# The conditioning vectors of a four-layer decoder trunk, made in pieces between other work on 8 cores

## The diff under test

Ahead of layer 0 only its attention shift and scale are made. The other four vectors of a layer are made in 16 pieces of 512 columns, a piece after every second chunk of that layer's projections; the attention shift and scale of the next layer in 16 pieces of 256 columns inside the MLP. A piece is one load of 16 row blocks into one tile (over the `xs` or the upper `f512` buffers), 16 matmuls whose weight is a column of silu(c) broadcast to 32 columns and which go in turn to four quarters of the partitions of bank P6, a copy, and a store of the four partial rows to `modpart`. Later `_combine` reads the four partial rows of a whole vector and the bias, adds them and stores the vector. The column loads are split in two, one half before each norm. The fences go; `big` gets eight marks instead of one, and the MLP's hidden activations use one mark for each pair of row blocks.

```diff
-        wb = [sb("wb%d" % i, [128, 2048], BF16) for i in range(NW)]
+        wba = sb("wba", [128, NW * 2048], BF16)
+        wb = [_View(wba.t[:, 2048 * i:2048 * (i + 1)], Tok()) for i in range(NW)]
+        wba.k = [w_.k for w_ in wb]
...
-        xt = [_View(big.t[:, 0:4096].bitcast(F32), Tok()), _View(big.t[:, 4096:8192].bitcast(F32), Tok())]
-        xn = [_View(big.t[:, 8192 + 2048 * j_:8192 + 2048 * (j_ + 1)], Tok()) for j_ in range(4)]
-        fz = sb("fz", [128, 1], F32)
-
-        def fence():
-            fw.op("dve", lambda e: e.memset(fz.t[:], 0.0), writes=[fz.k, big.k, xt[0].k, xt[1].k] + [v_.k for v_ in xn])
+        bt = [Tok() for _ in range(8)]
+        big.k = bt
+        xt = [_View(big.t[:, 0:4096].bitcast(F32), bt[0:2]), _View(big.t[:, 4096:8192].bitcast(F32), bt[2:4])]
+        xn = [_View(big.t[:, 8192 + 2048 * j_:8192 + 2048 * (j_ + 1)], bt[4 + j_]) for j_ in range(4)]
         gbcs = [sb("gbc%d" % i, [128, 512], F32) for i in range(2)]
...
-        f512 = [sb("f512_%d" % i, [128, 512], F32) for i in range(8)]
+        f5a = sb("f5a", [128, 8 * 512], F32)
+        f512 = [_View(f5a.t[:, 512 * i:512 * (i + 1)], Tok()) for i in range(8)]
...
-        xs = [sb("xs%d" % i, [128, 512], F32) for i in range(8)]
+        xsa = sb("xsa", [128, 2 * 16 * 129], F32)
+        xs = [_View(xsa.t[:, 512 * i + 16 * (i // 4):512 * (i + 1) + 16 * (i // 4)], Tok()) for i in range(8)]
+        xsk = [x_.k for x_ in xs]
+        vaug = [_View(xsa.t[:, 2064 * i:2064 * (i + 1)].bitcast(BF16), xsk[4 * i:4 * i + 4]) for i in range(2)]
...
-        modk = [Tok() for _ in range(4)]
+        modk = [[Tok() for _ in range(6)] for _ in range(4)]
+        partk = [[Tok() for _ in range(6)] for _ in range(4)]
...
-        def phase_ada(nl):
...
-            for l in range(nl):
-                for eg in range(6):
-                    c0 = eg * 2048
-                    loads = []
-                    for kc in range(KC):
-                        def ld(b, kc=kc):
-                            fw.dma("pool", b.t[:], ada_w[l, kc * 128:(kc + 1) * 128, c0:c0 + 2048], writes=[b.k])
-                        loads.append(ld)
-                    ws = WStream(loads)
-                    for kc in range(KC):
-                        b = ws.get(kc)
-                        for j in range(4):
-                            mm(P[j].t[0:1, :], cb.t[:, kc:kc + 1], b.t[:, j * 512:(j + 1) * 512], kc == 0, kc == KC - 1,
-                               [cb.k, b.k], [P[j].k])
-                    fw.dma("sp", brow.t, ada_b[l:l + 1, c0:c0 + 2048], writes=[brow.k])
-                    for j in range(4):
-                        fw.op("dve", lambda e: e.tensor_tensor(out=mrow.t[:, j * 512:(j + 1) * 512], in0=P[j].t[0:1, :],
-                                                               in1=brow.t[:, j * 512:(j + 1) * 512], op=ALU.add),
-                              reads=[P[j].k, brow.k], writes=[mrow.k])
-                    fw.dma("sp", modrow[l:l + 1, c0:c0 + 2048], mrow.t, reads=[mrow.k], writes=[modk[l]])
...
+        adas = sb("adas", [128, 512], F32)
+        adsum = sb("adsum", [128, 96], F32)
+        ccol = small
+        cb = sb("cb", [128, 16], BF16)
+        fw.dma("sp", ccol.t[:, 0:16], c_in.rearrange("(kc p) -> p kc", p=128), writes=[ccol.k], allow_slow_non_contiguous=True)
+        fw.op("act", lambda e: e.activation(out=cb.t[:], in_=ccol.t[:, 0:16], func=AF.Silu), reads=[ccol.k], writes=[cb.k])
+
+        class AdaStream:
+
+            def __init__(self, jobs, tiles, n, lead=1):
+                self.jobs = []
+                for l, eg in jobs:
+                    for c0 in range(0, 2048, n):
+                        self.jobs.append((l, eg, c0))
+                self.tiles, self.n, self.lead = tiles, n, lead
+                self.loaded = 0
+                self.done = 0
+                self.combos = []
+
+            def _load(self):
+                l, eg, c0 = self.jobs[self.loaded]
+                t = self.tiles[self.loaded % len(self.tiles)]
+                n = self.n
+                col = eg * 2048 + c0
+                fw.dma("pool", t.t.rearrange("p (kc n) -> p kc n", kc=16),
+                       ada_w[l].rearrange("(kc p) n -> p kc n", p=128)[:, :, col:col + n], writes=[t.k])
+                self.loaded += 1
+
+            def step(self):
+                while self.combos:
+                    self._combine(*self.combos.pop(0))
+                if self.done >= len(self.jobs):
+                    return
+                if self.loaded == self.done:
+                    self._load()
+                    if self.lead:
+                        return
+                l, eg, c0 = self.jobs[self.done]
+                t = self.tiles[self.done % len(self.tiles)]
+                n = self.n
+                tv = t.t.rearrange("p (kc n) -> p kc n", kc=16)
+                for kc in range(16):
+                    cg = kc % 4
+                    mm(P[6].t[32 * cg:32 * cg + 32, 0:n], cb.t[:, kc:kc + 1].to_broadcast([128, 32]), tv[:, kc, :], kc < 4, kc >= 12,
+                       [cb.k, t.k], [P[6].k])
+                fw.op("dve", lambda e: e.tensor_copy(out=adas.t[:, 0:n], in_=P[6].t[:, 0:n]), reads=[P[6].k], writes=[adas.k])
+                col = eg * 2048 + c0
+                fw.dma("sp", modpart[l, :, col:col + n], adas.t[0:128:32, 0:n], reads=[adas.k], writes=[partk[l][eg]])
+                self.done += 1
+                if c0 + n == 2048:
+                    self.combos.append((l, eg))
+                if self.loaded < len(self.jobs):
+                    self._load()
+
+            def _combine(self, l, eg):
+                c0 = eg * 2048
+                pv = adsum.t[:, 0:64].rearrange("p (a n) -> p a n", a=4)
+                fw.dma("sp", pv, modpart[l, :, c0:c0 + 2048].rearrange("a (p n) -> p a n", p=128), reads=[partk[l][eg]], writes=[adsum.k])
+                fw.dma("sp", adsum.t[:, 64:80], ada_b[l, c0:c0 + 2048].rearrange("(p n) -> p n", p=128), writes=[adsum.k])
+                ao = adsum.t[:, 80:96]
+                fw.op("dve", lambda e: e.tensor_tensor(out=ao, in0=pv[:, 0, :], in1=pv[:, 1, :], op=ALU.add), reads=[adsum.k], writes=[adsum.k])
+                fw.op("dve", lambda e: e.tensor_tensor(out=ao, in0=ao, in1=pv[:, 2, :], op=ALU.add), reads=[adsum.k], writes=[adsum.k])
+                fw.op("dve", lambda e: e.tensor_tensor(out=ao, in0=ao, in1=pv[:, 3, :], op=ALU.add), reads=[adsum.k], writes=[adsum.k])
+                fw.op("dve", lambda e: e.tensor_tensor(out=ao, in0=ao, in1=adsum.t[:, 64:80], op=ALU.add), reads=[adsum.k], writes=[adsum.k])
+                fw.dma("sp", modrow[l, c0:c0 + 2048].rearrange("(p n) -> p n", p=128), ao, reads=[adsum.k], writes=[modk[l][eg]])
+
+            def finish(self):
+                while self.done < len(self.jobs) or self.combos:
+                    self.step()
+
+        xs_ada = [_View(xsa.t[:, 2064 * i_:2064 * i_ + 2048].bitcast(BF16), xsk[4 * i_:4 * i_ + 4]) for i_ in range(2)]
+        xs_ada = [_View(xsa.t[:, 0:4096].bitcast(BF16), xsk)]
+        wb_ada = [_View(wba.t[:, 8192 * i_:8192 * (i_ + 1)], wba.k[4 * i_:4 * i_ + 4]) for i_ in range(2)]
+        f5_ada = [_View(f5a.t[:, 2048:4096].bitcast(BF16), [f512[i_].k for i_ in range(4, 8)])]
+        a0_ = AdaStream([(0, 0), (0, 1)], wb_ada + xs_ada, 512, lead=0)
+        a0_._load()
+        a0_._load()
+        a0_.finish()
...
+        def load_layer_cols(l, which):
+            def col(dst_j, src_ap, mk_):
+                fw.dma("sp", colm.t[:, dst_j, :], src_ap.rearrange("(kc p) -> p kc", p=128), reads=mk_, writes=[colk],
                        allow_slow_non_contiguous=True)
+            if which == 0:
+                col(0, modrow[l, 0:D], [modk[l][0]])
+                col(1, modrow[l, D:2 * D], [modk[l][1]])
+                col(4, attn_norm_g[l, :], [])
+                a, scj, gj = 6, 1, 4
+            else:
+                col(2, modrow[l, 3 * D:4 * D], [modk[l][3]])
+                col(3, modrow[l, 4 * D:5 * D], [modk[l][4]])
+                col(5, mlp_norm_g[l, :], [])
+                a, scj, gj = 7, 3, 5
+            fw.op("dve", lambda e: e.scalar_tensor_tensor(out=colm.t[:, a, :], in0=colm.t[:, scj, :], scalar=1.0, in1=colm.t[:, gj, :],
+                                                          op0=ALU.add, op1=ALU.mult), reads=[colk], writes=[colk])
 
         def load_gbc(l, which, dt):
             off = (2 * D if which == 0 else 5 * D) + dt * 512
             gbi[0] += 1
             g_ = gbcs[gbi[0] % 2]
-            fw.dma("sp", g_.t[:], modrow[l, off:off + 512].partition_broadcast(128), reads=[modk[l]], writes=[g_.k])
+            fw.dma("sp", g_.t[:], modrow[l, off:off + 512].partition_broadcast(128), reads=[modk[l][2 if which == 0 else 5]], writes=[g_.k])
             return g_
 
         def phase_norm(l, which):
             aj, shj = (6, 0) if which == 0 else (7, 2)
-            fence()
...
             ws = WStream(loads, pf=4)
```

(40 more changed lines are left out.)

## What the kernel has to compute

```python
def reference(x, c, positions, ada_w, ada_b, ...):
    mod_all = jnp.einsum('bd,lde->lbe', jax.nn.silu(c), ada_w) + ada_b[:, None, :]   # ada_w (4, 2048, 12288)
    for i in range(DEPTH):                                                           # 4 layers
        sh1, sc1, g1, sh2, sc2, g2 = jnp.split(mod_all[i][:, None, :], 6, axis=-1)
        h = rms_norm(x, attn_norm_g[i]) * (1.0 + sc1) + sh1
        ...                                      # y = nsa_mixer(h) or diff_mixer(h), x is (8, 2048, 2048)
        x = x + g1 * y
        h = rms_norm(x, mlp_norm_g[i]) * (1.0 + sc2) + sh2
        x = x + g2 * sqrelu_mlp(h, mlp_w1[i], mlp_w2[i])
    return x
```

## Baseline

| | |
|---|---|
| time, median of 3 | 20944.27 us (20930.5 to 20949.71) |
| span of the profiled execution, slowest core (7) | 21232.3 us |
| spans of cores 0 to 3 / 4 to 7, medians | 20885.7 / 21135.0 us, granted clock 0.835 / 0.819 |
| TensorE busy (core 7) | 16368.9 us, 77% of the span |
| VectorE, ScalarE, GpSimd busy | 5159.2, 5490.3, 2733.3 us |
| matmuls of the conditioning vectors | x1536, 707.8 us busy, 663.3 us idle before them |
| share of the chain in loads of `ada_w` | 5% |

### One profiled run, no edit

One profiled execution on the slowest core, in us unless ns is written; L12 is line 12 of the kernel. 1 busy time (PEld: TensorE's weight loads), 2 busy tenths in 40 slices (PEclk: granted clock), 3 DMA queues, 4 the chain that ended last, 5 costly groups with the idle time before them and its releaser, 6 DMA issues.

```text
span 21232.3 us, 213642 instructions; the slowest of 8 cores (20865.5 to 21232.3 us)
## 1 busy us (share of the span) xinstructions
PE 16368.9 (77%) x67124; PEld 6523.8 (31%) x67124; DVE 5159.2 (24%) x9709; ACT 5490.3 (26%) x9797; POOL 2733.3 (13%) x3154
## 2 busy tenths in 40 slices
PE   3559655569997976779998755577999886679999
PEld 0114111124443432234443211123444332233343
DVE  0013233332222401222223133332222411121111
ACT  0024244421002534320005244432000534410000
POOL 1112011100110311101002111110100211100000
PEclk6559666689998987789998766688999887678888
DMA  9974100046776410367874200026787420056766
GB/s 183 170 138 71 24 8 8 10 111 137 144 139 140 70 40 18 74 138 143 155 145 82 51 8 8 10 57 140 141 153 149 80 56 18 20 131 130 143 130 132
DMA packets 1628542, 1968.91 MB, mean 93 GB/s; under 512 B 518240, under 2 KB 1173728, under 8 KB 1606912
## 3 DMA queue, kind: packets, MB, share of 16 engines
q0 software_dynamic: 941152, 873.18, 29.3%
q1 hardware_dynamic: 686288, 1082.05, 17.6%
HBM read 2366.40 MB, written 461.57 MB: 133 GB/s over the span
## 4 chain that ended last, share of the span: by engine, by line
PE 63%; DMA 15%; DVE 7%; ACT 6%; issue 6%; POOL 2%; DVEq 0%; SPq 0%; ACTq 0%; POOLq 0%
PE P L322 62%; DMA wb<-ada_w 5%; DVE b L909 2%; DMA gbc<-modrow 1%; DVE f L563 1%; DMA big<-qT_s 1%; DMA big<-xres 1%; DMA xres<-xs 1%; DMA big<-kT_s 1%; DMA xs<-xres 1%; POOL f L805 1%; DVE f L800 1%; ACT big L465 1%; ACT hT L476 1%; DMA big<-v_s 1%
## 5 line engine op out<-in xcount | busy, mean ns | idle before, releaser
L322 PE MATMUL P<-hT,wb 128*128 128x512 bf16 x24704 | 5609.0, 389 | 0.0
L322 PE MATMUL P<-wb,big 128*128 128x512 bf16 (+1 forms) x16400 | 3849.8, 391 | 322.0 <-DVE f L563 263.2
L322 PEld LDWEIGHTS P<-hT,wb 128*128 128x128 bf16 x24704 | 2464.4, 100 | 3064.9 <-issue 633.9
L322 PEld LDWEIGHTS P<-wb,big 128*128 128x128 bf16 (+1 forms) x16400 | 1620.5, 100 | 2554.5 <-issue 1098.4
L632 ACT ACTIVATE b<-P 128x512 bf16<-128x512 f32 x1024 | 611.6, 597 | 6754.5 <-PE P L322 5609.6
L322 PE MATMUL P<-b,big 128*128 128x512 bf16 x4208 | 1765.5, 473 | 542.8 <-DVE b L909 197.7
L322 PE MATMUL P<-b,ones 128*128 128x512 bf16 x3640 | 1709.7, 470 | 461.2 <-ACT b L1068 461.2
L322 PE MATMUL P<-big 128*128 128x512 bf16 (+1 forms) x2928 | 1323.0, 477 | 750.4 <-ACT b L829 522.5
L322 PE MATMUL P<-wb,hT 128*128 128x512 bf16 x7168 | 1647.4, 395 | 174.5 <-DVE f L563 63.6
L118 POOL DMA_DIRECT2D wb<-mlp_w x1024 | 758.5, 741 | 7939.9 <-PE P L322 7905.0
L563 DVE TENSOR_TENSOR f<-P,gbc 128x512 f32<-128x512 f32 x1280 | 813.1, 685 | 3652.3 <-PE P L322 3156.1
(11 more groups left out here) (134 smaller groups left out, 9905.9 us busy)
## 6 DMA issues: line engine op xcount, KB each, us to landing
wb<-mlp_w POOLq DMA_DIRECT2D x1024, 512.0 KB, 8.8
xs<-xres SPq DMA_DIRECT2D x1280, 256.0 KB
xres<-xs SPq DMA_DIRECT2D x1280, 256.0 KB
wb<-ada_w POOLq DMA_DIRECT2D x384, 512.0 KB, 18.2
big<-xres SPq DMA_DIRECT2D x128, 1024.0 KB
wb<-diff_w_in POOLq DMA_DIRECT2D x96, 512.0 KB, 8.6
wb<-nsa_w_in POOLq DMA_DIRECT2D x80, 512.0 KB, 7.2
gbc<-modrow SPq DMA_DIRECT2D x144, 256.0 KB
```

Source lines behind the costliest of these rows:

```text
L322: return fw.op("pe", lambda e: e.matmul(out_ap, lhsT=lhsT, rhs=rhs, start=start, stop=stop), reads=reads, writes=writes)
```

## A guess before measuring

The stretch before the first norm was taken as bound by weight arrival, the projections by TensorE. 20944 - 1086 + 190 + 76 - 30 = 20094 us; predicted 20080 us, range 19960 to 20210.

## Timing with the edit

The kernel now needs 4.6% less time.

The changed kernel takes 0.954 of the time before, 95% interval 0.952 to 0.956; the executions that count took 19956.69 and 20004.11 us, those before 20930.5 to 20949.71 us. By the ratio the change is worth some 960 us; 0.9542 of 20944 is 19985 us.

A forecast was written before the change was run, and what follows sets the result against it.

The forecast's parts named there:

- The term for the stretch ahead: Before the first norm: 2 vectors stay, 8 pieces, two loaded before 190 us; column loads start near 287, not 1373.5: 1086 us saved.
- The matmuls of the pieces: In projections and MLPs: 64 pieces cost 220 us, 48 cost 83 us at full price; 190 us taken in all.
- The DMA has room.: In the projections: a piece's load, 13 us alone, has two chunks' time, 31 us; no cost counted.
- the rival of the forecast: Piece loads queued ahead of projection weights starve TensorE, 13 us for each of 112 pieces, 1456 us: about 21340 us; slower 0.02.
- The combinings: SyncE and VectorE wait for small transfers: 12 us before each of three norms, about 40 us in the norm-rope chain; 76 us.
- Column loads are split, not added.: Loads before the norms: splitting them between the two norms adds no loads; no cost counted.
- The finer marks: Shared buffer in the MLPs: finer marks save part of the 13.3 us wait for the squared ReLU, 30 us over the kernel.
- The main term: Before the first norm: vector making, bound by weight arrival with nothing beside it, mostly moves out; 1086 us saved.

## Looking back

### Why the prediction was right, and where its sum was off

**The main cause.** The forecast was 20080 us in a range of 19960 to 20210 (its terms add up to 20094); about 19985 us was measured, near the lower end, and one of the two times, 19956.69 us, lies below it. It said that the making of all vectors ahead of layer 0 is bound by the arrival of the weights, that nothing runs beside it, and that whatever is moved out shortens the chain. That is what happened: from the start to the first norm's transpose the kernel took 1406.0 us before and 303.9 us after. With the new pieces kept but all of them put ahead again that stretch took 1550.4 us and the kernel 1.0014 of the time before (interval 0.9935 to 1.0093). So neither the new form of the matmuls nor the marks, but the place of the loads gives the gain. The loads lie now where TensorE is the limit: in the projections the DMA share went from 0.49 to 1.00 with TensorE busy for 200 of 200 us in both.

**The term for the stretch ahead.** 1086 us was forecast from 190 us plus six loads at the old rate, 1102 measured. The loads came a little slower than reckoned (pieces 14.8 us apart, 204.16 to 218.92, not 12.9). Against that, three pieces and not two were there when the silu of c was, the matmuls started 7 us earlier, at 183, and half of the column loads left the stretch.

**The matmuls of the pieces, the term that was mis-sized.** The forecast counted 220 and 83 us if each matmul costs a full one, and took 190 us because no row showed whether matmuls to different quarters overlap. A piece lengthens its chunk by 1.1 us, so 64 of them make 70 us, and 48 pieces of 0.65 us in the MLPs 31 us, 101 us in all. They do overlap, four at a time: 16 take 1.04 us. With the same 16 matmuls broadcast to 128 weight columns they take 3.62 us and the chunk 19.0 us instead of 16.6. But the kernel's going in turn over the quarters doesn't do it, as the forecast supposed it might: with four in a row to the same quarter they took 1.08 us. The Trainium skill, "TensorE: Matmul & The Clock Gate", section "Why this matters for your kernels", gives 2.38 times for three matmuls of 32 columns whose outputs each start in a quarter of their own. In this case the gain is 3.62 to 1.04, 3.5 times for four. With four in a row to the same quarter it was as good as kept (1.08 us), so as far as the order of the program goes the condition of a quarter for each was not needed; here the measurement decides. Whether TensorE overlapped matmuls of one quarter or took those of several out of order, the records don't show.

**"The DMA has room."** The forecast gave a piece's load 13 us alone and two chunks' time. True in the steady state: from the second piece of a layer on, chunks with one are at 16.6 us (15.5 before the change; 14.9 for 13.8 where the chunk has no norm), and leaving all later pieces out won back 100.5 us in the projections, of which 70 are the matmuls. The other 30 are the first piece of each layer, which was loaded only one chunk ahead, some 15.5 us, while a load took 20.4 us from issue to landing (median of all such loads, core 4): it waited 7.34 us in layer 0 and 25.4 us in the four layers. The forecast had no term for that. All waits of TensorE for these weights, the stretch ahead included, were 64.1 us in 7 times on core 4; the rival of the forecast, 13 us of waiting for each of 112 pieces and 21340 us, did not come.

**The combinings.** The forecast took 76 us for reading, adding and storing the partial rows: 12 us before each of the three norms that follow an MLP, and 40 us for disturbing the chain of norm and rotation, neither from a row. Without the later pieces the three MLP stages fell by 44 us, of which 31 are matmuls, so some 13 us are left for the combinings there. The idle time before those norms, 32.2 us with the pieces and 25.6 without, puts them at 20 us, and none shows in the chunks. The term was too high by about 60 us, against which the 30 us of the first pieces stand.

**"Column loads are split, not added."** They lie on the path in either half. The half that moved behind the output projection made that stage 50 us longer in four layers (the longest wait at that norm went from 18.2 to 38.6 us); issued behind the last piece of the projections instead, it cost nothing: 1086.5 us against 1140.8, and 19885.09 us for the kernel. The same loads had stood before the first norms, and there they were gained: without the later pieces TensorE was idle for 25.6 us before the norm behind an MLP, against 37.8 before the change, as three loads fewer at 3 to 4 us each would make it. That is 37 us for three MLPs, and the rest lies in the stretch ahead. So the sum was not far off, but the forecast did not see that the move exposed these loads at the second norm and could have hidden them.

**The finer marks.** 30 us was forecast; the wait of 13.3 us in each MLP went away entirely, 53 us, and came back with the single mark. Little of it reached the time. The last MLP, which has no pieces, took 1935.5 us before and 1934.2 after. Over all four MLPs the waits for the multiplication by the gate grew from 304.5 to 322.8 us (in the last one 90 to 93 us before, 89 to 116 after, depending on the core), and 276 matmuls in place of 184 took the 0.63 us of the lower clock instead of 0.38, about 20 us more. Whether the missing waits brought this about stays open; what the marks are worth by themselves isn't shown.

**What was luck.** The main term was right by its mechanism. The terms for what comes back were off one by one: the matmuls 89 us and the combinings some 60 us too high, the first pieces 30 us short, and 41 us less in the attention, which nothing in the forecast explains. By the stages the kernel gained 1000 us where the terms add up to 850. That the slowest core, whose time counts, gained 40 us less than the mean brought the time back towards the forecast, and the range had 25 us left.

**What stays open.** The attention stages became 41 us shorter, nearly all in layers 1 and 3, of whose attention the change touches only the fence ahead of it and the marks of the shared buffer. With fences and the single mark back all four were 21 us longer again, but only 9 us of that lie in these two layers, where 37 had been saved. The granted clock in layer 3's attention was 0.727 to 0.730 before (1214 to 1217 us) and 0.734 to 0.743 after (1190 to 1204 us); why it was granted more isn't shown, and the 41 us are 4% of the gain.

### What to carry to other kernels

A stretch at a DMA share near 1 beside an idle TensorE, and a later one where TensorE is full and the DMA is at half, are two halves of one stage: moving the loads from the first into the second is worth nearly their whole time, here 1102 us for 145 us of cost, and 50 us of small loads that came to stand before a norm. Price the matmuls that move along with them by how many weight columns they use, not only by the columns that they stream: 32 columns overlapped here, 128 and 1 did not. Then look at the first load of each new stream, which waited here with one chunk of lead where those with two did not, and at small loads that the move has put in front of a norm.

### What the hardware showed that I had not expected

Matmuls with 128x32 weights start four within 0.04 us, and the groups of four follow 0.216 us (512 columns) or 0.110 us (256 columns) apart. With 512 columns this holds also when the program has each four in a row add into the same 32 partitions (which of them start together, the records don't name); with 128x128 weights each takes its own 0.216 us. Matmuls with 128x1 weights, as before the change, did not overlap: four took 1.87 us in the stretch where sixteen with 128x32 weights took 1.90.
